# Key/value pieces of the last heads and the gate pieces placed anew in the weight stream; two pieces as plain float32

## The chip, the cores and the metric

The kernel runs on the 8 cores of one Trainium2 chip, each with its own instruction streams and no traffic between the cores. The metric is the device time of the slowest core in microseconds (us). Everything is float32 at the interface.

## The reference, cut to what matters

One layer of a hybrid encoder, for a prompt of 512 frames and for 64 new frames of a running stream with 1024 cached ones. D_MODEL is 2048, there are 8 heads of 128, D_ATTN and D_CONV are 1024.

```python
h = _rmsnorm(x, norm_g) * (1 + scale[:, None]) + shift[:, None]      # shift, scale, gate from silu(c) @ w_ada + b_ada
z = jnp.einsum('btd,de->bte', h, w_in)
q, k, v, f_logit, g_a, glu_in, g_b, m_a, m_b = jnp.split(z, _split_points(), axis=-1)
q = _rmsnorm(q.reshape(B, T, N_HEADS, HEAD_DIM), q_g)
k = _rmsnorm(k.reshape(B, T, N_HEADS, HEAD_DIM), k_g)
logf = jax.nn.log_sigmoid((f_logit + b_f).astype(jnp.float32))
...
y_a = attn * jax.nn.silu(g_a)          # attn: forgetting attention over 512 keys, or 1024 cached + 64 new
ga_lin, ga_gate = jnp.split(glu_in, 2, axis=-1)
u = ga_lin * jax.nn.sigmoid(ga_gate)
cv, new_buf = _depthwise_causal(u, buf0, conv_w, conv_b)             # 31 taps
cv = jax.nn.silu(_layernorm(cv, ln_g, ln_b))
y_b = cv * jax.nn.silu(g_b)
p_a = jnp.einsum('btc,cd->btd', y_a, w_oa)
p_b = jnp.einsum('btc,cd->btd', y_b, w_ob)
merged = jax.nn.sigmoid(m_a) * p_a + jax.nn.sigmoid(m_b) * p_b
out = jnp.einsum('btd,de->bte', merged, w_out)
x = x + gate[:, None] * out
```

## The kernel before

Seven cores take 74 prompt frames each, the eighth the 64 new ones. Every core needs keys and values of a window of 512 frames, so each works out `h` for its 512 slots (transposed, 16 tiles of 128 channels), the keys and values for all 512, and everything else for its own 74 rows (104 for the convolution's input). All weights go through every core: 338 pieces of 128 x 1024 floats (512 KB; 448 KB for the first 16 `kv0` pieces) are read from HBM by SyncE into a ring `w_raw` of 12 slots. The order of the pieces is written out in `make_plan`, and all engines walk through this one stream.

A product in float32 is made of three products in the reduced form fp32r: ScalarE writes the high part of a piece (`w_hi`, L719, `hi(n)`), VectorE the low part in place (`w_lo`, L929, `lo(n)`), and TensorE multiplies high by high, high by low and low by high. A slot is free for the next load when TensorE has used the piece twelve before (`w_used`; SyncE waits for it in `wait_used`). ScalarE and VectorE split ahead of TensorE: 7 split pieces (`LEAD`) before the first merge-gate chunk (`FIRST_M`), 4 (`LEAD_M`) from there, by the table `AHEAD`.

Kinds of pieces: `ada` (modulation, multiplied raw in the first stage, to about 160 us) and `kv0` (keys and values of heads 0 to 2 and keys of 3); `kv` h v r (head h, v = 0 keys, 1 values, half r of the contraction: 8 tiles x 3 = 24 matmuls of 512 columns); `chunk` name c q (512 columns c of a projection, eighth q of the contraction: 2 tiles x 3 = 6 matmuls of 512 columns; names q, ga, gl, gg, gb, and the merge gates ma, mb); `gate` (one tile of the output gate's weights: no TensorE, one VectorE instruction L942 on the raw piece, which adds to `gate_acc`); `pa` and `pb` (w_oa, w_ob) and `out` (w_out), 6 matmuls each. The order before: q(0); then nine chunks of 8 pieces, ga(0), gl(0), gg(0), q(1), ga(1), gl(1), gg(1), gb(0), gb(1), each with two `kv` pieces mixed in (after its pieces 3 and 7), the first eight also with four `gate` pieces; then ma and mb for four column blocks; pa and pb for four; out.

Each stage beside the pieces (a head's squares, norm, scores, softmax, turning, values; the convolution; layer norm; merge) stands in `make_plan` at a step of the stream: `at` puts it on an engine's list at step n, `pe` also adds its TensorE time, `follows(us, n)` and `begins(us, n)` find the step that lies so many us of estimated TensorE time later. Each engine works on step n's stages, then on the splits of `AHEAD[n]`; an engine blocked by a stage's wait holds back the splits behind it. The head chain is in this order: `k_square`, `k_sum`, `k_root`, `k_norm`, `k_join`, `scores` (2 to 3 matmuls per bank of PSUM), `score_max`, `exp`, turns of v and of the probabilities, `values`, `attend`; `keep_kv` copies a head's keys or values out of PSUM bank `B_KV`, which all `kv` pieces share. SyncE loads `past_k` and `past_v` of a head and stores k and v at such steps too.

The depthwise convolution is GpSimd's: 31 taps as multiply (L689) and add (L695) for each of two halves; a half can begin when `conv_in` has written `u` into `ext` (after gg(c), L1100). `channel_tiles` sums its result for the layer norm. At its end GpSimd adds the bias row to the output gate (L701) when `b_row` has landed. The merge gates' sigmoids go to `z_sig` and `nat` for c = 0 and to `m_sig` for the others, which lies over the memory of `past_k` and `past_v`, so they wait for the values of the last head. `chunk_bank` alternates between two PSUM banks while `kv` pieces are left and takes three after that (`TWO_BANKS`).

## Time and profile before

| | |
|---|---|
| median of 3 runs | 638.08 us (637.81 to 664.14) |
| the profiled execution, device time | 639.1 us |
| its span on the slowest core | 637.4 us (630.1 to 637.4 over the cores) |
| busy on that core | PE 593.2, DVE 473.8, ACT 369.2, POOL 184.5 us |
| moved by DMA | 192.53 MB, mean 302 GB/s |

The page and all rows are of the slowest core. PE is TensorE, DVE VectorE, ACT ScalarE, POOL GpSimd, SP SyncE. Where the views name L1481, L1462, L1498 and L1511, these are the matmuls of chunk, kv, pa/pb and out pieces. A busy time counts an instruction from start to end; matmuls overlap, so their spacing and not their duration is their price. "Idle before" is time that the engine stood still ahead of an instruction, and after the arrow stands what ended it.

### The profile page before, as it was taken

The numbers are of one execution on the slowest core, as the hardware profiler recorded it, in microseconds if no ns is written. First come the engines' busy times: TensorE is split into PE (matmuls) and PEld (weight loads), VectorE is DVE, ScalarE is ACT, GpSimd is POOL, SyncE is SP. The second block draws the span as 40 slices with busy tenths as digits, with TensorE's granted clock in tenths as the row PEclk, the third lists the DMA queues.
The fourth block names the chain that finished last, engine by engine and source line by source line (L and its number), as shares of the span: only waits on it lengthen the run. The fifth ranks groups of instructions, "written<-read, shape, count | busy, mean of one in ns | idle before, by whom it ended". The sixth has DMA issues, their size and how long they took to land.

```text
span 637.4 us, 8524 instructions; the slowest of 8 cores (630.1 to 637.4 us)
## 1 busy us (share of the span) xinstructions
PE 593.2 (93%) x3146; PEld 398.9 (63%) x3146; DVE 473.8 (74%) x498; ACT 369.2 (58%) x467; POOL 184.5 (29%) x147
## 2 busy tenths in 40 slices
PE   6469899999999999999999999999989999899986
PEld 4137666668576777776777777765555565556553
DVE  3523333347688777789999987977977887999786
ACT  5423333337666746474755637667658976676663
POOL 2000000000000000099999909999920002000000
PEclk9769999999999999999999999999989999799999
DMA  8999999999999999999999999979979999999991
GB/s 240 315 339 318 323 321 333 321 323 333 324 291 303 274 325 290 330 279 324 274 309 302 313 301 302 296 244 273 323 231 314 339 339 310 326 345 314 342 317 63
DMA packets 56937, 192.53 MB, mean 302 GB/s; under 512 B 9966, under 2 KB 10350, under 8 KB 56383
## 3 DMA queue, kind: packets, MB, share of 16 engines
q1 hardware_dynamic: 56896, 191.99, 95.1%
q8 instruction: 25, 0.41, 0.3%
q14 instruction: 16, 0.13, 0.1%
HBM read 190.62 MB, written 1.34 MB: 301 GB/s over the span
## 4 chain that ended last, share of the span: by engine, by line
PE 52%; DMA 24%; POOL 13%; DVE 5%; ACT 3%; SPq 2%; issue 1%; POOLq 0%; ACTq 0%; DVEq 0%
DMA w_raw<-in_w 20%; PE ps L1481 19%; PE ps L1462 11%; POOL acc L695 7%; POOL taps L689 6%; PE ps L1498 5%; PE ps L1292 5%; DVE w_lo L929 2%; DMA x_t<-in_x 2%; PE ps L1511 2%; PE ps L1399 2%; PE ps L1418 2%; PE ps L1263 2%; ACT w_hi L719 2%; DMA past_k<-in_past_k 1%
## 5 line engine op out<-in xcount | busy, mean ns | idle before, releaser
L929 DVE TENSOR_TENSOR w_lo<-w_raw,w_hi 128x1024 fp32r<-128x1024 f32 (+1 forms) x242 | 320.7, 1354 | 72.5 <-ACT w_hi L719 71.8
L719 ACT ACTIVATE w_hi<-w_raw 128x1024 fp32r<-128x1024 f32 (+1 forms) x242 | 248.1, 1048 | 131.2 <-DMA w_raw<-in_w 86.9
L689 POOL TENSOR_TENSOR taps<-ext,conv_w 128x296 f32<-128x296 f32 x62 | 80.4, 1298 | 285.0 <-DVE ext L1100 280.5
L1481 PE MATMUL ps<-w_hi,h_hi 128*74 128x512 f32 (+1 forms) x288 | 116.3, 404 | 2.6 <-DVE w_lo L929 2.5
L1481 PE MATMUL ps<-w_lo,h_hi 128*74 128x512 f32 (+1 forms) x288 | 113.6, 394 | 0.0
L1481 PE MATMUL ps<-w_hi,h_lo 128*74 128x512 f32 (+1 forms) x288 | 113.3, 393 | 0.0
L695 POOL TENSOR_TENSOR acc<-taps,acc 128x296 f32<-128x296 f32 x58 | 93.7, 1616 | 0.0
L1481 PEld LDWEIGHTS ps<-w_hi,h_hi 128*74 128x74 f32 (+1 forms) x288 | 43.1, 150 | 29.1 <-DVE w_lo L929 8.5
L1481 PEld LDWEIGHTS ps<-w_lo,h_hi 128*74 128x74 f32 (+1 forms) x288 | 43.0, 149 | 23.8 <-issue 0.5
L1462 PE MATMUL ps<-h_hi,w_hi 128*128 128x512 f32 x144 | 56.6, 393 | 0.0
L1462 PE MATMUL ps<-h_hi,w_lo 128*128 128x512 f32 x144 | 56.2, 390 | 0.0
L1462 PE MATMUL ps<-h_lo,w_hi 128*128 128x512 f32 x144 | 56.0, 389 | 0.0
L1481 PEld LDWEIGHTS ps<-w_hi,h_lo 128*74 128x74 f32 (+1 forms) x288 | 43.2, 150 | 20.0 <-issue 0.4
L1292 PE MATMUL ps<-h_hi,w_hi 128*128 128x512 f32 x112 | 46.0, 411 | 0.0
L942 DVE SCALAR_TENSOR_TENSOR gate_acc<-w_raw,c_silu,gate_acc 128x1024 f32<-128x1024 f32 x30 | 45.1, 1503 | 0.0
L1263 PE MATMUL ps<-w_raw,c_pad 128*32 128x256 f32 x512 | 37.7, 423 | 8.0 <-DMA w_raw<-in_w 7.9
L1292 PE MATMUL ps<-h_hi,w_lo 128*128 128x512 f32 x112 | 43.9, 392 | 0.0
L1292 PE MATMUL ps<-h_lo,w_hi 128*128 128x512 f32 x112 | 43.7, 390 | 0.0
L757 ACT ACTIVATE x_t<-x_t,shift_s,scale_c 128x448 f32<-128x448 f32 x16 | 12.1, 754 | 44.8 <-DVE scale_c L993 44.8
L971 DVE TENSOR_TENSOR h_lo<-x_t,h_hi 128x512 fp32r<-128x512 f32 x16 | 11.0, 688 | 35.1 <-PE ps L1302 32.7
L1263 PEld LDWEIGHTS ps<-w_raw,c_pad 128*32 128x32 f32 x512 | 15.6, 118 | 28.8 <-DMA w_raw<-in_w 16.4
L1462 PEld LDWEIGHTS ps<-h_hi,w_hi 128*128 128x128 f32 x144 | 27.0, 188 | 5.9
(193 smaller groups left out, 749.0 us busy)
## 6 DMA issues: line engine op xcount, KB each, us to landing
w_raw<-in_w SPq DMA_DIRECT2D x322, 512.0 KB, 9.1
w_raw<-in_w_kv SPq DMA_DIRECT2D x16, 448.0 KB, 10.9
past_v<-in_past_v SPq DMA_DIRECT2D x8, 576.0 KB, 6.6
x_t<-in_x SPq DMA_DIRECT2D x4, 1024.0 KB, 11.0
past_k<-in_past_k SPq DMA_DIRECT2D x8, 512.0 KB, 8.3
x_own<-in_x_own SPq DMA_DIRECT2D x4, 128.0 KB
out_y<-y_out SPq DMA_DIRECT2D x4, 128.0 KB
ext<-in_state SPq DMA_DIRECT2D x1, 416.0 KB, 11.4
```

The lines of the kernel that those rows point to most:

```text
L689: pool.tensor_tensor(taps[:, w % 2], ext[:, four, w:w + OWN], conv_w[:, four, w:w + 1].broadcast_to([P, HC, OWN]), ALU.mult).then_inc(conv ...
L695: pool.tensor_tensor(acc[:] if w < W else cv[:, four], taps[:, (w - 1) % 2], acc[:] if w > 1 else conv_w[:, four, W:W + 1].broadcast_to([P ...
L719: act.activation(w_hi[:, s % PARTS, 0:w], w_raw[:, n % RING, 0:w], ACT.Copy).then_inc(hi_ready, 1)
L929: dve.tensor_tensor(w_lo[:, n % RING, 0:w], w_raw[:, n % RING, 0:w], w_hi[:, s % PARTS, 0:w].bitcast(F32), ALU.subtract).then_inc(lo_ready, 1)
L942: ins = dve.scalar_tensor_tensor(out=dst, in0=w_raw[:, n % RING], scalar=c_silu[:, k:k + 1], in1=dst, op0=ALU.mult, op1=ALU.add)
L1263: mm = pe.matmul(ps[TC * j:TC * (j + 1), B_SS, 0:2 * P], c_pad[:, CK * q + kk], w_raw[:, n % RING, 2 * P * j:2 * P * (j + 1)], start=(q == ...
L1292: mm = pe.matmul(ps[:, j], w[:, P * j:P * (j + 1)], x[:, k], start=(k == 0 and m == 0), stop=(k == KT - 1 and m == 2))
L1399: mm = pe.matmul(ps[0:OWN, b, 0:n], qn[:, t], past_k[:, at - WIN:at - WIN + n] if at else kn[:], start=False, stop=True)
L1418: mm = pe.matmul(ps[0:OWN, B_AV, 0:P], p_t[0:n, j], v_tok[:, j] if j < ST else past_v[0:n, j - ST], start=(j == 0), stop=(j == KEY_T - 1))
L1462: mm = pe.matmul(ps[:, B_KV], w[:, P * kk:P * (kk + 1)], x[:, k], start=(k == 0 and m == 0), stop=(k == KT - 1 and m == 2))
L1481: mm = pe.matmul(ps[0:WIN - first, chunk_bank(name, c)], x[:, k, first:WIN], w[:, CW * kk:CW * (kk + 1)], start=(k == 0 and m == 0), stop= ...
L1498: mm = pe.matmul(ps[0:OWN, 2 * (j % 2) + b], x[:, k], w[:, CW * kk:CW * (kk + 1)], start=(k == 0 and m == 0), stop=(k == H - 1 and m == 2))
```

## The change

- The stream's order. The first three chunks (ga(0), gl(0), gg(0)) have three gate pieces instead of four; gl(1) has no key/value pieces; kv(6,0) moves from gl(1) to gg(1), kv(6,1) from gg(1) to gb(0), kv(7,0) from gb(0) to gb(1), which also has three gate pieces; the two pieces of kv(7,1) stand after ma(0) and after mb(0). The number of pieces of each kind is the same, and so is the order from ma(1) on. What is planned from these positions (heads 4 to 7, u(1), gb) moves along.
- `TWO_BANKS` is counted from the last kv piece, so ma(0) and mb(0) fall under it, and the banks of the later chunks are others; the waits of pa and pb for them are written anew.
- The merge gates' sigmoids for c > 0 are planned no earlier than two steps after the last values; the channel sums begin at ma(2), piece 1, and not at ma(1), piece 5.
- The last two pieces, out(3,6) and out(3,7), are not split. ScalarE makes a float32 copy `mg_f` of the last merged block (after `merged_low`), and TensorE multiplies it with the raw weights: 2 float32 matmuls per piece instead of 6.

```diff
--- before.py
+++ after.py
@@ -127,11 +127,12 @@
 
     stream += chunk("q", 0)
     later_keys = HEADS0 + 1
-    for own, (h, v), n in ((("ga", 0), (3, 1), 4), (("gl", 0), (4, 0), 4), (("gg", 0), (4, 1), 4),
-                           (("q", 1), (5, 0), 4), (("ga", 1), (5, 1), 4), (("gl", 1), (6, 0), 4),
-                           (("gg", 1), (6, 1), 4), (("gb", 0), (7, 0), 4), (("gb", 1), (7, 1), 0)):
-        stream += mixed(key_value(h, v), chunk(*own), n)
-    stream += [u for c in range(KT // HC) for name in ("ma", "mb") for u in chunk(name, c)]
+    for own, keys, n in ((("ga", 0), (3, 1), 3), (("gl", 0), (4, 0), 3), (("gg", 0), (4, 1), 3),
+                         (("q", 1), (5, 0), 4), (("ga", 1), (5, 1), 4), (("gl", 1), None, 4),
+                         (("gg", 1), (6, 0), 4), (("gb", 0), (6, 1), 4), (("gb", 1), (7, 0), 3)):
+        stream += mixed(keys and key_value(*keys), chunk(*own), n)
+    stream += mixed(key_value(H - 1, 1), chunk("ma", 0) + chunk("mb", 0), 0)
+    stream += [u for c in range(1, KT // HC) for name in ("ma", "mb") for u in chunk(name, c)]
     stream += [(name, j, r) for j in range(KT // HC) for name in ("pa", "pb") for r in range(H // CK)]
     last = HC // CK
     stream += [("out", j, q) for j in range(2) for q in range(PIECES - last)]
@@ -219,8 +220,6 @@
             n = follows(4, n)
             pe(n, 0.3, "turn", "gb", c)
             at("act", n + 1, "gate_cols", c)
-        if name in ("ma", "mb"):
-            at("act", n + 1, "merge_gate", name, c)
 
     start, squares, b, d = first + 1, first + 1, bias, first
     kept = {}
@@ -274,11 +273,13 @@
         at("dve", d + 1, "attend", t)
         start = b + 1
 
+    for name, c in [u[1:3] for u in stream if u[0] == "chunk" and u[3] == 0 and u[1] in ("ma", "mb")]:
+        at("act", max(where["chunk", name, c, PIECES - 1] + 1, d + 2 if c else 0), "merge_gate", name, c)
     n = max(follows(3, d + 1), where["chunk", "ma", 0, 0])
     pe(n, 0.5, "turn_attended")
     at("act", n + 1, "attended_high")
     at("dve", begins(1, n), "attended_low")
-    n = where["chunk", "ma", 1, 5]
+    n = max(where["chunk", "ma", 2, 1], follows(3, d + 1))
     at("dve", n, "channel_tiles", 0)
     n = follows(4, n)
     pe(n, 0.2, "channel_sum", 0)
@@ -317,10 +318,13 @@
 STREAM, PLAN = make_plan()
 STEPS = len(STREAM) + 2
 RAW_ONLY = ("ada", "gate")
-SPLIT = {}
+UNSPLIT = (len(STREAM) - 2, len(STREAM) - 1)
+USED, SPLIT = {}, {}
 for _n, _u in enumerate(STREAM):
     if _u[0] not in RAW_ONLY:
-        SPLIT[_n] = len(SPLIT)
+        USED[_n] = len(USED)
+        if _n not in UNSPLIT:
+            SPLIT[_n] = len(SPLIT)
 WHERE = {u: n for n, u in enumerate(STREAM)}
 KV0_PIECES = [n for n, u in enumerate(STREAM) if u[0] == "kv0"]
 FIRST = KV0_PIECES[-1] + 1
@@ -346,7 +350,7 @@
 
 def multiplied(n):
 
-    return SPLIT[n] + 1
+    return USED[n] + 1
 
 
 def chunk_done(name, c):
@@ -391,6 +395,7 @@
         y_out = sb("y_out", [OWN, D])
         mg_hi = sb("mg_hi", [P, KT, OWN], F32R)
         mg_lo = sb("mg_lo", [P, KT, OWN], F32R)
+        mg_f = sb("mg_f", [P, HC, OWN])
         mg = sb("mg", [OWN, CW])
         mg_a = sb("mg_a", [OWN, CW])
         mg_b = sb("mg_b", [OWN, CW])
@@ -529,6 +534,7 @@
         ch_summed = sem("ch_summed")
         ln_rooted, ln_scaled, ln_silued, yb_ready = sem("ln_rooted"), sem("ln_scaled"), sem("ln_silued"), sem("yb_ready")
         yb_hi_ready, yb_lo_ready = sem("yb_hi_ready"), sem("yb_lo_ready")
+        mg_f_ready = sem("mg_f_ready")
         m_evac, mg_ready, mg_turned, mg_hi_ready, mg_lo_ready, y_mult, y_ready = (
             sem(n) for n in ("m_evac", "mg_ready", "mg_turned", "mg_hi_ready", "mg_lo_ready", "y_mult", "y_ready"))
         dve_step = sem("dve_step")
@@ -904,6 +910,9 @@
                     j, = arg
                     act.wait_ge(mg_turned, j + 1)
                     act.activation(mg_hi[:, HC * j:HC * (j + 1)].rearrange("p j q -> p (j q)"), ps[:, B_SC + j % 2, 0:HC * OWN], ACT.Copy).then_inc(mg_hi_ready, 1)
+                    if j == KT // HC - 1:
+                        act.wait_ge(mg_lo_ready, j + 1)
+                        act.activation(mg_f[:].rearrange("p j q -> p (j q)"), ps[:, B_SC + j % 2, 0:HC * OWN], ACT.Copy).then_inc(mg_f_ready, 1)
 
             for n in range(FIRST, STEPS):
                 for s in PLAN["act"].get(n, []):
@@ -1448,7 +1457,11 @@
 
             def piece(n):
                 kind, *arg = STREAM[n]
-                pe.wait_ge(lo_ready, SPLIT[n] + 1)
+                if n in SPLIT:
+                    pe.wait_ge(lo_ready, SPLIT[n] + 1)
+                else:
+                    pe.wait_ge(*slot_landed(n))
+                    pe.wait_ge(mg_f_ready, 1)
                 if kind == "kv":
 
                     h, v, r = arg
@@ -1485,11 +1498,10 @@
                     j, r = arg
                     b = kind == "pb"
                     if r == 0:
+                        if j < 2:
+                            pe.wait_ge(m_ready, max([i - GATED + 1 for i, c in enumerate(CHUNKS) if i >= GATED and chunk_bank(*c) == 2 * j + b], default=1))
                         if j == 0:
-                            pe.wait_ge(m_ready, 2 * KT // HC - 2 + b)
                             pe.wait_ge(yb_lo_ready if b else ya_lo_ready, 1)
-                        if j == 1:
-                            pe.wait_ge(m_ready, 2 * KT // HC)
                         if j >= 2:
                             pe.wait_ge(m_evac, 2 * (j - 1))
                     for kk in range(CK):
@@ -1507,13 +1519,17 @@
                         pe.wait_ge(y_mult, j - 1)
                     for kk in range(CK):
                         k = CK * q + kk
-                        for m, (x, w) in enumerate(frames_first(n, (mg_hi, mg_lo))):
-                            mm = pe.matmul(ps[0:OWN, B_F + j % 2], x[:, k], w[:, CW * kk:CW * (kk + 1)],
-                                           start=(k == 0 and m == 0), stop=(k == KT - 1 and m == 2))
+                        if n in SPLIT:
+                            for m, (x, w) in enumerate(frames_first(n, (mg_hi, mg_lo))):
+                                mm = pe.matmul(ps[0:OWN, B_F + j % 2], x[:, k], w[:, CW * kk:CW * (kk + 1)],
+                                               start=(k == 0 and m == 0), stop=(k == KT - 1 and m == 2))
+                        else:
+                            mm = pe.matmul(ps[0:OWN, B_F + j % 2], mg_f[:, k - KT + HC], w_raw[:, n % RING, CW * kk:CW * (kk + 1)],
+                                           start=False, stop=(k == KT - 1))
                 mm.then_inc(w_used, 1)
 
             for n in range(FIRST, STEPS):
-                if n in SPLIT:
+                if n in USED:
                     piece(n)
                 for s in PLAN["pe"].get(n, []):
                     stage(*s)
```

## Rows read from the trace of the kernel before

**Rows 1.** Stretches: us, busy (x count) PE, PEld, DVE, ACT, POOL, PEclk, DMA share, GB/s.

```profile
182.00:266.00 84.00, 84.00 (x415) 62.25 (x414) 67.09 (x76) 49.69 (x64) 0.00 (x0) 1.00 0.98 298
...
314.00:366.00 52.00, 52.00 (x261) 39.27 (x260) 51.93 (x45) 29.47 (x37) 50.75 (x31) 1.00 0.98 309
366.00:423.00 57.00, 57.00 (x281) 42.06 (x280) 49.97 (x43) 36.16 (x44) 39.93 (x31) 1.00 0.93 293
...
450.00:480.00 30.00, 26.78 (x123) 16.54 (x122) 26.76 (x23) 17.61 (x21) 15.72 (x12) 0.94 0.86 273
...
510.00:539.00 29.00, 29.00 (x127) 17.85 (x126) 23.97 (x21) 20.55 (x21) 0.45 (x1) 1.00 0.98 326
539.00:606.00 67.00, 62.47 (x262) 36.75 (x261) 59.13 (x55) 44.38 (x47) 4.10 (x1) 0.95 1.01 331
```

**Rows 2.** Groups by line, VectorE: first two 182 to 266 us, last two 314 to 366.

```profile
L929 DVE TENSOR_TENSOR w_lo<-w_raw,w_hi 128x1024 fp32r<-128x1024 f32 x32 | 38.7, 1219 | 11.7 <-ACT w_hi L719 11.7
L942 DVE SCALAR_TENSOR_TENSOR gate_acc<-w_raw,c_silu,gate_acc 128x1024 f32<-128x1024 f32 x12 | 15.3, 1275 | 0.0
...
L929 DVE TENSOR_TENSOR w_lo<-w_raw,w_hi 128x1024 fp32r<-128x1024 f32 x20 | 32.0, 1629 | 0.0
L942 DVE SCALAR_TENSOR_TENSOR gate_acc<-w_raw,c_silu,gate_acc 128x1024 f32<-128x1024 f32 x8 | 13.5, 1686 | 0.0
```

**Rows 3.** TensorE in order of time (start, us), the first from the chain of waits.

```profile
505.49 19.65 PE ps L1481 x84
...
232.50 0.66 PE L1396 MATMUL ps<-g_rows,sel 128*74 128x512 f32 x3
...
234.98 0.46 PE L1481 MATMUL ps<-w_hi,h_hi 128*104 128x512 f32 x1
...
313.65 1.03 PE L1418 MATMUL ps<-v_tok,p_t 128*74 128x128 f32 x8
...
315.85 0.48 PE L1481 MATMUL ps<-w_hi,h_hi 128*104 128x512 f32 x1
...
447.94 0.45 PE L1481 MATMUL ps<-w_hi,h_hi 128*74 128x512 f32 x1 [0.17 <-DVE w_lo L929]
...
449.57 0.45 PE L1481 MATMUL ps<-w_hi,h_hi 128*74 128x512 f32 x1
```

**Rows 4.** VectorE in order of time, in gg(1).

```profile
340.43 5.11 DVE L929 TENSOR_TENSOR w_lo<-w_raw,w_hi 128x1024 fp32r<-128x1024 f32 x3
```

**Rows 5.** GpSimd in order of time, between the convolution's halves.

```profile
364.40 1.63 POOL L695 TENSOR_TENSOR cv<-taps,acc 128x296 f32<-128x296 f32 x1
382.00 1.34 POOL L689 TENSOR_TENSOR taps<-ext,conv_w 128x296 f32<-128x296 f32 x2 [15.97 <-DVE ext L1100]
383.30 0.69 POOL L695 TENSOR_TENSOR acc<-taps,conv_w 128x296 f32<-128x296 f32 x1
```

**Rows 6.** Waits of TensorE: three rows in order of time, the last of waits.

```profile
467.52 0.55 PE L1355 MATMUL ps<-ch_sum,ones 128*128 128x74 f32 x2 [2.89 <-DVE ch_sum L1169]
...
538.55 4.54 POOL L701 TENSOR_TENSOR gate_acc<-gate_acc,b_row 1x2048 f32<-1x2048 f32 x1 [72.30 <-DMA b_row<-in_b_gate]
...
544.24 0.71 PE L1498 MATMUL ps<-w_hi,ya_hi 128*74 128x512 f32 x1 [3.88 <-DVE w_lo L929]
...
PE ps L1511 <- DVE y_gated L1214: 2.4, 1, 2.4
```

**Rows 7.** ScalarE's split, 545 to 628 us (group by line).

```profile
L719 ACT ACTIVATE w_hi<-w_raw 128x1024 fp32r<-128x1024 f32 x51 | 53.8, 1059 | 22.4 <-DMA w_raw<-in_w 21.9 <-PE ps L1511 0.2
```

**Rows 8.** The gate sum, float32 of 512 columns: by line (ns min/median/max), then in time.

```profile
L1437 PE MATMUL ps<-gate_acc,ones x8: 590/592/592, 554.0 to 573.9; 128*74 128x512 f32 x8
...
553.98 1.02 PE L1437 MATMUL ps<-gate_acc,ones 128*74 128x512 f32 x2
```

**Rows 9.** The tail: VectorE's last splits and TensorE's last wait.

```profile
626.03 4.62 DVE L929 TENSOR_TENSOR w_lo<-w_raw,w_hi 128x1024 fp32r<-128x1024 f32 x4
...
627.30 0.45 PE L1511 MATMUL ps<-w_hi,mg_hi 128*74 128x512 f32 x1 [0.84 <-DVE w_lo L929]
```

## The prediction, made before the run

> **What bounds the kernel now.** I read the stretches first. From 182 to 423 us TensorE is busy the whole time, while the DMA engines' share is 0.98, 0.98 and 0.93: they run behind TensorE and are stopped now and then by the ring of 12 slots [rows 1]. VectorE is not far off: 67 of 84 us before the convolution starts on GpSimd, but 51.93 of 52 us in 314 to 366, beside it. Its split of a weight piece (L929) takes 1.22 us without the convolution and 1.63 with it, a gate piece (L942) 1.28 and 1.69 [rows 2]. Then TensorE's share falls: it has holes in 450 to 480 (DMA share 0.86) and from 539 on [rows 1]. In 545 to 628 ScalarE's split waits 21.9 us for landings [rows 7]: there the transfers set the pace. So three stages: TensorE-bound to about piece 226, a patchy middle, a DMA-bound end. Where the patches come from is in the timelines: TensorE idle 2.9 us for the sums that wait for the end of the convolution, 3.9 us for a split on VectorE, till 544.24, right after GpSimd's 4.5 us for the gate bias, 2.4 us for VectorE's residual, which stands behind a split in its queue [rows 6].
>
> **Prices.** 84 matmuls in 19.65 us are 0.23 us each [rows 3]: a chunk, pa, pb or out piece (6) costs TensorE 1.39 us, a key/value piece (24) 5.5 us. Scores of a head take 2.5 us (232.50 to 234.98), values 2.2 us (313.65 to 315.85) [rows 3]; I take 0.3 us for turning v and 0.5 us for the probabilities, estimates from their 4 and 9 short transposes. A piece of 0.524 MB at 326 to 331 GB/s [rows 1] lands every 1.6 us. Per piece, then, the transfer is dearer than a chunk's matmuls and far cheaper than a key/value piece's.
>
> **The change, on TensorE's clock.** The order of the stream is the same up to q(0). Both kernels have 226 pieces before ma(1)'s first one, which TensorE starts at 449.57 us [rows 3]; key/value work moves later, but none of it past that piece. TensorE never waits from 182 to 423, so moving matmuls inside it brings nothing by itself; only two small stages of head 7 (turn of v, probabilities: 0.8 us) move past 226. Apart from that, the end of stage one can only come earlier by the waits for VectorE just before it, where a piece takes 1.63 us (447.94 to 449.57) for 1.39 us of work [rows 3]: over three such pieces 0.7 us. The start of stage two is thus 449.6 - 0.8 - 0.7 = 448.1 us, plus whatever the new order makes TensorE wait.
>
> *The new wait.* gl(1) now has no key/value pieces: 12 pieces, for which TensorE needs 8 x 1.39 + 2.5 + 0.3 = 13.9 us after the values of head 3, from 315.85 to 329.8. VectorE still has 8 splits and 4 gates, 8 x 1.63 + 4 x 1.69 = 19.8 us, beside the head's own steps (about 5 us), and it is already full there [rows 1, 2]. Before, it finished the first kv split of gg(1) at 345.5 (340.43 + 5.11) [rows 4]. Two splits fewer on the way to it, 3.3 us, against small steps of head 4 that come later now, put it between 342 and 343.5. TensorE would want it at 329.8 + 4 x 1.39 + 0.5 + 2.2 = 338.1. It waits some 5 us in gl(1) and the first half of gg(1). In gb(0) and gb(1) VectorE has 20 splits, now 7 gates instead of 4, and about 9 us of head work: 32.6 + 11.8 + 9 = 53.4 us; TensorE has 16 x 1.39 + 4 x 5.5 + about 7 = 51.2 us. And the break of the convolution, 366 to 382 [rows 5], shrinks, since u(1) is turned after fewer key/value pieces. I put 3.5 us more of waiting there, so 8.5 us in all; bounds 2 us (VectorE keeps its lead from the lighter first blocks) and 23 us (rival 1). In ma(0) and mb(0) the two pieces of kv(7,1) cover VectorE: 16 x 1.39 + 11 + 5.4 for values 6, scores 7 and turns = 38.6 us of TensorE, against 18 splits (29.3 us) and some 5.5 us of steps. Stage two starts at 448.1 + 8.5 = 456.6.
>
> The three gates that leave the first blocks run under the convolution in gb(1) now: 3 x (1.69 - 1.28) = 1.2 us, inside the 11.8. VectorE's split is 0.41 us longer beside the convolution [rows 2], while a short step of GpSimd takes 0.69 us [rows 5]. The Trainium skill, "SBUF — State Buffer", section "Who interferes with whom", says that a VectorE instruction with two SBUF inputs and a GpSimd instruction that reads SBUF shut each other out for the whole instruction, by a lock. By that rule, with GpSimd always queued, each of the 53 splits and gates from gl(1) to gb(1) would wait up to 0.69 us and not 0.41, up to 15 us in all on top of my sum, which is rival 1; the trace's mean over 20 splits is against it.
>
> *What the middle and the end give back.* From 449.57 to 633.1 TensorE has 112 pieces (155.7 us), values 2.2, turning and two sums about 1.3, four gate sums and four turns of the merged block 4.7: 163.9 of 183.5 us. 19.6 us are waits and slow clock. Afterwards:
> - The convolution's second half starts when u(1) is written, now after kv(6,0) and ahead of kv(6,1): near 369 instead of 382 [rows 5], and ends near 455; the sums are moved to ma(2). The 2.9 us, and the clock that fell with it (0.94 in 450 to 480 [rows 1]), go: about 4.5 us.
> - TensorE reaches 226 seven us later, while the ring keeps the transfers up to ten pieces ahead. It then needs 66.7 + 0.8 + 2.2 + 1.3 = 71.0 us for the 48 pieces to pa(0) and the stages among them, and reaches pa(0) near 530 with some waits; the transfers need 48 x 1.6 = 77, but have their ten pieces of lead. So TensorE and not the landing sets the time there, and splits are ready early. The 3.9 us behind the bias add (with slow clock after, 0.95 in 539 to 606 [rows 1]), the 2.4 us residual wait, and some 3 us of landing waits mostly go.
> - ScalarE's stops for tables and SiLU stay, and merges on VectorE (88% busy in 539 to 606 [rows 1]) leave some: I keep 5.5 us of the 19.6. Bounds: 2 and 19.6.
>
> *Merge gates.* Moved behind the values and to other PSUM banks: the same 8 sigmoids. They are hidden by four pieces of lead (5.6 us); if that cover is gone each costs about 1 us on TensorE.
>
> *The last two pieces in plain float32.* Four matmuls of 512 columns instead of twelve. The gate sum is such a one: two records of 0.59 us in 1.02 us, so 0.43 apart, 0.86 us per matmul [rows 8]. 4 x 0.86 = 3.44 against 12 x 0.23 = 2.79: 0.65 us more when TensorE is the last to be free, which the tail shows even before: from 627.30 on it runs four pieces without a gap [rows 9]. If the landing were last, skipping 1.06 us of ScalarE's split [rows 7] and 1.2 of VectorE's would, less the 0.65, give about 1.5 us back. I take +0.65. The extra copy on ScalarE stands behind merged_low, about 1.5 us, hidden by the lead.
>
> **Sum.** Stage one: -0.7 - 0.8 + 8.5 = +7.0. After: -14.1 (19.6 to 5.5) + 0.8 + 0.65 = -12.65. Together -5.7 us: last matmul at 627.4, span 637.4 to 631.7. Transfers allow it: with 8 pieces ahead at 530, 55 remain, 88 us and 1.8 for x_own, last landing 620. The profiled run was 639.1 us, the median of the runs 638.1: I forecast 638.1 - 5.7 = 632.4.
>
> **Rivals.**
> 1. *VectorE takes it all* (slower). If under the longer, unbroken convolution each of the 53 splits and gates from gl(1) to gb(1) has to let a whole GpSimd step of 0.69 us pass, 1.22 + 0.69 = 1.91 us instead of 1.63, the wait is 8.5 + 53 x 0.28 = 23 us, time 647. It decides from 14 us of waiting, 0.11 us more per instruction. For it: VectorE at 51.93 of 52 [rows 1]. Against: TensorE did keep up there. 12%.
> 2. *The transfers still set the end* (about nothing, 636 to 640). The first blocks have three gate pieces fewer per same TensorE time, so the DMA engines idle more before 266 and less later; if the ring's idle time is only moved, the last landing stays where it is, about 628 (the last split ends at 626.03 + 4.62 = 630.65 [rows 9], less 1.2 and 1.06), and only 1.5 us of the split saved in the tail is left: 637. For it: 21.9 us of landing waits [rows 7]. Against: the shares 0.93 and 0.86 [rows 1] are idle time that TensorE's lateness caused. 20%.
> 3. *More than I say.* Waiting 5 us, later waits 2 us: 632.4 - 3.5 - 3.5 = 625.4, with the transfers' 620 + 2 + 4.3 as floor: 619 to 626. 13%.
> Forecast (626 to 636): 55%.
>
> Range: rival 3's lower end to the mild part of rival 1: 625 to 641. About 2% (12.8 us) is what a measurement of this kernel tells from no change, so faster means under 625.3, slower over 650.9: 12%, 86%, 2%.
>
> **What would show it.** TensorE idle <- w_lo in 325 to 350 (5 us) and a start of ma(1) near 456; if that is under 451, the new wait was wrong. VectorE at 100% from 280 to about 420. GpSimd's second half starting near 369, no wait for ch_sum. pa(0) near 530 and no wait after the bias add over 1 us; landing waits of ScalarE after 545 under 10 us, or rival 2 holds. Last piece: four float32 matmuls about 0.86 us apart. A granted clock under 1.0 in 325 to 350 would make it worse than said.

## The result, and the profile after

The changed kernel takes 646.33 us (median of 4 runs, 645.55 to 647.77) against 638.33 us for the kernel before on the same chip: ratio 1.0129, 95% interval 1.0112 to 1.0146. It is 1.3% slower, where 632.4 us, 0.9% faster, was forecast. The profiled execution took 647.77 us, its span is 646.1 us on core 1; before it was core 1 too, with 637.4 us.

To see where the time went, cut each core's timeline at the first matmul of four chunks. Medians over the eight cores, in us, with core 1 (the slowest) behind them (q, ga, gl, gg, gb, ma, mb and pa are the names of the chunks, "gl(1)" is the second chunk of gl):

| stretch on TensorE | before | after | core 1 before | core 1 after |
|---|---|---|---|---|
| start of q(0) | 162.2 | 163.1 | 161.8 | 163.9 |
| q(0) to gl(1) | 153.3 | 153.4 | 154.1 | 160.8 |
| gl(1) to ma(1) | 133.7 | 144.2 | 133.7 | 144.0 |
| ma(1) to pa(0) | 78.2 | 72.7 | 78.1 | 72.7 |
| pa(0) to the last matmul | 101.0 | 100.8 | 105.4 | 100.3 |

On core 1 that is +2.1, +6.7, +10.3, -5.4 and -5.1: +8.6 us, the last matmul at 641.7 and not 633.1. On every core the stretch from gl(1) to ma(1) is 9 to 13 us longer (133.7 to 133.9 before, 143.1 to 146.2 after), and on every core ma(1) to pa(0) is 3 to 6 us shorter. Behind pa(0) the median has not moved.

The stretches of core 1 after the change, in the columns of [rows 1]:

```profile
266.00:314.00 48.00, 48.00 (x234) 33.83 (x233) 38.84 (x38) 25.93 (x38) 33.77 (x25) 0.96 0.87 275
314.00:366.00 52.00, 46.69 (x222) 32.75 (x222) 50.79 (x39) 27.65 (x34) 50.70 (x33) 1.00 0.95 303
366.00:423.00 57.00, 52.86 (x254) 37.88 (x253) 52.77 (x47) 35.00 (x43) 46.11 (x33) 1.00 0.86 285
450.00:480.00 30.00, 30.00 (x142) 19.83 (x141) 24.85 (x22) 18.73 (x24) 19.67 (x14) 1.00 0.78 248
510.00:539.00 29.00, 27.09 (x119) 16.60 (x118) 24.05 (x23) 28.40 (x37) 0.00 (x0) 1.00 1.00 333
539.00:606.00 67.00, 63.82 (x281) 38.52 (x280) 61.73 (x59) 45.89 (x52) 5.16 (x1) 1.00 1.00 330
```

TensorE (first number behind the length) stood idle for 0.55 us in all from 182 to 423 before (in 266 to 314; the prediction read none); after the change it has 46.69 of 52 and 52.86 of 57. From 450 to 480 it is full, with the clock at 1.00, as forecast. But the DMA share of those 30 us fell from 0.86 [rows 1] to 0.78: TensorE comes later, so it frees the ring's slots later. The waits themselves, TensorE's of core 1 from 160 to 650 us (us in total, times, the longest):

```profile
PE ps L1494 <- DVE w_lo L938: 7.0, 5, 1.8
PE ps L1387 <- DVE y_a L1168: 5.1, 3, 2.9
PE ps L1510 <- DVE w_lo L938: 3.2, 2, 1.7
PE ps L1387 <- DVE sq_lo L1127: 3.1, 1, 3.1
PE ps L1494 <- DVEq L1102: 1.4, 1, 1.4
PE ps L1524 <- DVE y_gated L1223: 1.3, 1, 1.3
PE ps L1359 <- DVE nat L1116: 1.1, 1, 1.1
PE ps L1524 <- DVE w_lo L938: 0.5, 1, 0.5
```

L1494 is the chunks' matmul, L1387 the first one of `k_sum`. The forecast had named splits as the only new wait; the second row it had not: `k_sum` waiting for VectorE's `attend` (`y_a`). TensorE's timeline has the places:

```profile
265.46 0.47 PE L1387 MATMUL ps<-sq_hi,ones_r 128*128 128x512 f32 x1 [2.90 <-DVE y_a L1168]
...
341.46 0.48 PE L1494 MATMUL ps<-w_hi,h_hi 128*104 128x512 f32 x1 [1.80 <-DVE w_lo L938]
344.96 0.48 PE L1494 MATMUL ps<-w_hi,h_hi 128*104 128x512 f32 x1 [1.26 <-DVE w_lo L938]
350.10 0.48 PE L1494 MATMUL ps<-w_hi,h_hi 128*104 128x512 f32 x1 [1.74 <-DVE w_lo L938]
...
391.06 0.47 PE L1387 MATMUL ps<-sq_hi,ones_r 128*128 128x512 f32 x1 [1.67 <-DVE y_a L1168]
```

The 4.8 us at 341 to 350 are the 5 us forecast for gl(1) and gg(1). VectorE had no slack there. Its two large groups in 314 to 366, core 1:

```profile
L938 DVE TENSOR_TENSOR w_lo<-w_raw,w_hi 128x1024 fp32r<-128x1024 f32 x20 | 33.9, 1724 | 0.0
L951 DVE SCALAR_TENSOR_TENSOR gate_acc<-w_raw,c_silu,gate_acc 128x1024 f32<-128x1024 f32 x9 | 15.3, 1702 | 0.0
```

No split and no gate piece was waited for (the last number is the idle time ahead of them), and so it is on all eight cores from gl(1) to the start of gb(0): apart from `past_k` (below), VectorE never stood still for a landing or a high part. In this kernel the waits of gl(1) and gg(1) are VectorE's, as forecast.

The waits for `y_a` come from the plan. `follows` and `begins` place `k_sum` a number of estimated microseconds behind the squares; in the old order that put `k_sum(3)` at step 124 and `values(1)` at step 129. With one gate piece fewer in each of ga(0), gl(0) and gg(0), both fall on step 126, `k_sum` directly behind `values`. It has to wait for `attend` of the head just multiplied, and `attend` stands on VectorE behind the splits up to eight places ahead. `k_sum(6)` and `k_sum(7)` fell on the same steps as `values(5)` and `values(6)`. VectorE's one standstill in 314 to 366, which core 1 did not have before ([rows 1]: 51.93 of 52 us):

```profile
336.12 1.85 DVE L938 TENSOR_TENSOR w_lo<-w_raw,w_hi 128x1024 fp32r<-128x1024 f32 x1
339.14 0.65 DVE L1140 TENSOR_TENSOR kn<-kn,past_k 128x448 f32<-128x448 f32 x1 [1.17 <-DMA past_k<-in_past_k]
```

`k_join(5)` waits for `past_k` of its head (1.1 to 3.2 us on seven of the eight cores), which SyncE can load only after `scores(4)`, and which then stands behind weight pieces in the queue.

### The profile page after: what moved, and what is told of

Its sections match the earlier page's. It is cut to its first block, busy times and chain, and to the rows that moved or that the text cites. A ratio compares the mean times of both kernels' runs of the same rounds, so it can differ in the third digit from the quotient of the medians.

```text
span 646.1 us, 8516 instructions; the slowest of 8 cores (636.4 to 646.1 us)
## 1 busy us (share of the span) xinstructions
PE 593.2 (92%) x3142; PEld 398.6 (62%) x3142; DVE 469.6 (73%) x496; ACT 369.1 (57%) x469; POOL 185.9 (29%) x147
## 4 chain that ended last, share of the span: by engine, by line
PE 55%; DMA 22%; DVE 10%; SPq 5%; issue 4%; ACT 3%; DVEq 0%; ACTq 0%
PE ps L1494 22%; DMA w_raw<-in_w 21%; PE ps L1475 11%; DVE w_lo L938 6%; PE ps L1510 4%; PE ps L1524 4%; PE ps L1301 4%; SPq L578 2%; PE ps L1408 2%; ACT w_hi L725 2%; DVE gate_acc L951 2%; SPq L629 2%; PE ps L1272 2%; DMA past_k<-in_past_k 1%; PE ps L1427 1%
## 5 line engine op out<-in xcount | busy, mean ns | idle before, releaser
L938 DVE TENSOR_TENSOR w_lo<-w_raw,w_hi 128x1024 fp32r<-128x1024 f32 (+1 forms) x240 | 314.1, 1345 | 78.4 <-ACT w_hi L725 77.8
L725 ACT ACTIVATE w_hi<-w_raw 128x1024 fp32r<-128x1024 f32 (+1 forms) x240 | 242.9, 1046 | 120.9 <-DMA w_raw<-in_w 81.0
L695 POOL TENSOR_TENSOR taps<-ext,conv_w 128x296 f32<-128x296 f32 x62 | 84.9, 1371 | 288.2 <-DVE ext L1109 283.6
L1494 PE MATMUL ps<-w_hi,h_hi 128*74 128x512 f32 (+1 forms) x288 | 116.7, 405 | 8.6 <-DVE w_lo L938 7.0
L1494 PE MATMUL ps<-w_lo,h_hi 128*74 128x512 f32 (+1 forms) x288 | 114.2, 397 | 0.0
L1494 PE MATMUL ps<-w_hi,h_lo 128*74 128x512 f32 (+1 forms) x288 | 114.1, 396 | 0.0
L701 POOL TENSOR_TENSOR acc<-taps,acc 128x296 f32<-128x296 f32 x58 | 87.2, 1503 | 0.0
L1494 PEld LDWEIGHTS ps<-w_hi,h_hi 128*74 128x74 f32 (+1 forms) x288 | 43.4, 151 | 33.4 <-DVE w_lo L938 12.3
L1494 PEld LDWEIGHTS ps<-w_lo,h_hi 128*74 128x74 f32 (+1 forms) x288 | 43.2, 150 | 24.1 <-issue 1.1
L1475 PE MATMUL ps<-h_hi,w_lo 128*128 128x512 f32 x144 | 56.2, 390 | 0.0
L1494 PEld LDWEIGHTS ps<-w_hi,h_lo 128*74 128x74 f32 (+1 forms) x288 | 43.3, 151 | 20.8 <-issue 0.9
L951 DVE SCALAR_TENSOR_TENSOR gate_acc<-w_raw,c_silu,gate_acc 128x1024 f32<-128x1024 f32 x30 | 46.7, 1557 | 0.0
L763 ACT ACTIVATE x_t<-x_t,shift_s,scale_c 128x448 f32<-128x448 f32 x16 | 12.1, 755 | 44.1 <-DVE scale_c L1002 44.1
```

What stands on the lines that cost most here:

```text
L695: pool.tensor_tensor(taps[:, w % 2], ext[:, four, w:w + OWN], conv_w[:, four, w:w + 1].broadcast_to([P, HC, OWN]), ALU.mult).then_inc(conv ...
L701: pool.tensor_tensor(acc[:] if w < W else cv[:, four], taps[:, (w - 1) % 2], acc[:] if w > 1 else conv_w[:, four, W:W + 1].broadcast_to([P ...
L725: act.activation(w_hi[:, s % PARTS, 0:w], w_raw[:, n % RING, 0:w], ACT.Copy).then_inc(hi_ready, 1)
L938: dve.tensor_tensor(w_lo[:, n % RING, 0:w], w_raw[:, n % RING, 0:w], w_hi[:, s % PARTS, 0:w].bitcast(F32), ALU.subtract).then_inc(lo_ready, 1)
L951: ins = dve.scalar_tensor_tensor(out=dst, in0=w_raw[:, n % RING], scalar=c_silu[:, k:k + 1], in1=dst, op0=ALU.mult, op1=ALU.add)
L1475: mm = pe.matmul(ps[:, B_KV], w[:, P * kk:P * (kk + 1)], x[:, k], start=(k == 0 and m == 0), stop=(k == KT - 1 and m == 2))
```

## The experiments

Each ratio is to the kernel before on the same chip, with its 95% interval. "Stage" is the median over the cores of gl(1) to ma(1), "tail" that of ma(1) to the last matmul: 133.7 and 179.2 before, 144.2 and 174.3 after. They come from one profiled execution each, not all on the same chip, so a difference of 1 us between two of them is not a finding.

**The order alone.**

```diff
-UNSPLIT = (len(STREAM) - 2, len(STREAM) - 1)
+UNSPLIT = ()
```

> The new order with the last two pieces split as before. Theory A (all of the loss lies in the new order, and the float32 tail costs its 0.65 us because TensorE is the last to be free): 645.7 us against 646.3. Rival (the landing is last in the tail, so the tail edit saves about 1.5 us): 647.8.

Measured: 1.0130 (1.0102 to 1.0159), the ratio of the whole change (1.0129). All of the loss is the order's. The interval is too wide to tell the two theories on the tail apart; the next run does.

**The float32 pieces alone**, the other half, put on the kernel before.

> The old order with the last two pieces in plain float32. Theory A: 0.65 us more than before, 639.0. Rival (the landing is last): 1.5 us less, 636.8.

Measured: 1.0002 (0.9982 to 1.0023), which leaves out the rival's 1.5 us less (0.9977). From the start of out(3,4) to the last matmul TensorE takes 6.40 us instead of 5.76: +0.64 us. The eight records of the changed kernel's own profile:

```profile
638.13 3.60 PE L1527 MATMUL ps<-w_raw,mg_f 128*74 128x512 f32 x8
```

Two records a matmul, 3.6 us for four: 0.9 us each (0.86 forecast). The edit costs what was said, and is too small to be seen in the time.

**`k_sum` one step or more behind `values`**, on the changed kernel:

```diff
+        while t and any(s[0] == "values" for m in (n,) for s in stages["pe"].get(m, [])):
+            n += 1
         pe(n, 0.5, "k_sum", t)
```

> The changed kernel, with the three sums of squared keys (heads 3, 6 and 7) that the new plan puts on TensorE directly behind a head's values one step later. Theory B (a part of the loss is that each such sum waits for VectorE's attend of these values, 0.5 to 2.9, 1.7 and 0.6 us): each wait is shorter by up to a piece, 1.39 us; together about 2.5 us less, 643.8. Theory A (VectorE beside the convolution is the limit and the order of stages is not): the time saved is waited for at the next split, 646.3 within 0.5.

Measured: 1.0054 (1.0035 to 1.0074), against 1.0130 for the order alone on the same chip: 0.76% or 4.9 us, with both intervals somewhere from 2 to 8 us; theory B said 2.5. q(0) to gl(1) fell from 156.4 to 153.2 us, the stage from 145.3 to 143.4. Of the waits for `y_a` 0.9 us is left on core 1. About half of the loss is therefore a side effect, two stages that came to stand on one step.

**Only kv(7,1) moved**: gl(1) keeps its two key/value pieces, gb(1) has none.

```diff
-(("ga", 1), (5, 1), 4), (("gl", 1), None, 4),
-(("gg", 1), (6, 0), 4), (("gb", 0), (6, 1), 4), (("gb", 1), (7, 0), 3))
+(("ga", 1), (5, 1), 4), (("gl", 1), (6, 0), 4),
+(("gg", 1), (6, 1), 4), (("gb", 0), (7, 0), 4), (("gb", 1), None, 3))
```

> The changed kernel with only kv(7,1) moved: kv(6,0), kv(6,1) and kv(7,0) are back in gl(1), gg(1) and gb(0), so that gb(1) and not gl(1) has no key/value pieces; gates, planning rules and tail are those of the change. Theory A (the empty gl(1) under the convolution, where VectorE has no lead, makes the 12 us of waiting): the wait at gg(1) is gone, gl(1) to ma(1) takes about 137 us instead of 144, the later gains stay but the convolution ends near 466 as before: 636 to 640. Rival (any lateness of key/value work costs the same, wherever the empty chunk is): 644 to 647.

Measured: 1.0012 (0.9996 to 1.0029), theory A: stage 136.9 us, against 145.3 with the whole order on this chip: the unbroken gl(1) costs some 8 us of stage. With `k_sum` apart as well, here and in all runs below by the wider rule that it stands behind every `values` of its own step and the two before:

> The kernel with only kv(7,1) moved behind ma(0) and mb(0), and with k_sum(3) no longer directly behind the values of head 1 (one step or more later). Theory A (the two losses are separate, each a wait of TensorE for VectorE): TensorE reaches gl(1) at 315 to 318 us on every core instead of 319 to 325, and the time is 0.4 to 0.8% under that of the kernel with the last head alone moved, so 0.993 to 0.997 of the kernel before. Rival B (what TensorE wins ahead of gl(1) is lost again, because VectorE then is later behind TensorE and the transfers set the end): 1.000 to 1.002 of the kernel before, as without the edit.

Measured: 0.9985 (0.9963 to 1.0008), gl(1) at 311.7 to 315.7 us, stage 138.1, tail 173.6. Nineteen pieces in a row without a key/value piece stand now in gb(1) and ma(0) instead, three of them gates, and 2.8 us of waiting for splits appear there on core 3. The interval doesn't tell theory A from B.

**The gate bias on TensorE.** In the kernel before GpSimd's add at 538.55 [rows 6] is taken out, and each gate sum gets a second matmul:

```diff
-pe.matmul(..., ones[:, 0:OWN], gate_acc[:, ...], start=True, stop=True)
+pe.matmul(..., ones[:, 0:OWN], gate_acc[:, ...], start=True, stop=False)
+pe.matmul(..., ones[0:1, 0:OWN], b_row[:, ...], start=False, stop=True)
```

> The kernel before, with GpSimd's add of the gate bias row (4.5 us, on one partition) taken out; TensorE adds the row instead, one more float32 matmul of one partition by 512 columns behind each of the four gate sums. Theory A (the 3.9 us that TensorE waits till 544.24 for a split comes from VectorE standing still beside that add): the wait goes, VectorE's split there takes 1.2 us, the four extra matmuls cost up to 0.86 us each but lie where landings are waited for: time -2 to -4 us, ratio 0.994 to 0.997. Rival B (the landings set the end from 539 on, the wait is hidden): wait gone from that place, idle time of ScalarE for landings up by as much, ratio 0.999 to 1.002. Rival C (the extra matmuls count): +1 to +3 us, 1.002 to 1.005.

Measured: 0.9999 (0.9984 to 1.0013), the time of rival B. The 3.9 us wait of [rows 6] is gone, as theory A said of its cause. What remains is on its slowest core, core 4, the 67 us of [rows 1]'s last stretch, its matmuls for the row, and ScalarE's split from 545 to 628 us, the stretch of [rows 7]:

```profile
539.00:606.00 67.00, 65.97 (x277) 37.38 (x276) 57.56 (x58) 45.56 (x49) 0.00 (x0) 1.00 1.00 331
```
```profile
L1435 PE MATMUL ps<-b_row,ones 1*74 1x512 f32 x8 | 4.3, 617 | 0.0
```
```profile
L715 ACT ACTIVATE w_hi<-w_raw 128x1024 fp32r<-128x1024 f32 x51 | 53.4, 1058 | 19.8 <-DMA w_raw<-in_w 18.4 <-PE ps L1509 1.1
```

DMA share 1.00, 331 GB/s, and 18.4 us of landing waits where there were 21.9 [rows 7]; in the median of the cores 17.1 against 17.8. Rival B had said that they would grow by the wait that went, which they did not. A wait of TensorE taken out behind 539 us did not move the end. That the landings hold it is what the full DMA engines point to; no run here loosens them alone. The changed kernel shows the same from 545 to 637 us:

```profile
L725 ACT ACTIVATE w_hi<-w_raw 128x1024 fp32r<-128x1024 f32 x56 | 57.9, 1056 | 18.6 <-DMA w_raw<-in_w 18.5
```

**Three taps instead of 31**, in the changed kernel and in the kernel before, so that VectorE works alone nearly all the time:

> The changed kernel with 3 of the 31 taps of the convolution (28 taps in each half are left out, so y_b is not the reference's). Theory A (TensorE's waits between gl(1) and ma(1) come from VectorE, whose split takes 1.63 us beside GpSimd and 1.22 alone): the stretch from gl(1) to ma(1) falls from 144 to 146 us to 134 to 137 us, the waits for w_lo at 341 to 350 vanish, and the time falls by 9 to 14 us, to about that of the kernel before with the same taps left out (ratio between the two 0.998 to 1.006). Rival B (the order itself makes the waits: in 12 pieces without a key/value piece VectorE falls behind even when GpSimd is quiet, as the attend and k_sum waits do): the stretch stays above 141 us, and the distance to the kernel before with 3 taps stays 1.0 to 1.5%.

> The kernel before with 3 of the 31 taps of the convolution (28 taps in each half are left out, so y_b is not the reference's): the control for the changed kernel with the same edit. Both theories: the stretch from gl(1) to ma(1) stays near 133.5 us, since TensorE did not wait there; the wait for the channel sums (2.9 us) and the split's lateness before 450 go; what the DMA engines allow decides how much of it reaches the end: -2 to -6 us, ratio 0.990 to 0.997.

Measured: changed kernel 1.0108 (1.0073 to 1.0142), kernel before 0.9929 (0.9901 to 0.9957). Rival B holds: without the convolution the two are as far apart as with it or further (1.8%, with all taps 1.3%). The old order's stage is 133.0 and its tail falls from 179.2 to 173.4 us, a little more than the whole change gave. The new order's stage is 143.6, only 0.6 us less than with all taps. But the two halves of the stage say more than their sum (medians in us):

| stretch on TensorE | before | after | before, 3 taps | after, 3 taps |
|---|---|---|---|---|
| gl(1) to gb(0) | 56.2 | 50.5 | 56.2 | 45.6 |
| gb(0) to ma(1) | 77.5 | 94.1 | 76.8 | 98.3 |

With the quick split the same matmuls of gl(1) and gg(1) took 4.9 us less, which is about the 5 us that the forecast had put there. So VectorE's split beside GpSimd did make that wait. The 4.9 us were lost again in gb(0) and gb(1), where the next limit shows. TensorE's waits from 160 to 470 us on core 1 of the changed kernel with 3 taps:

```profile
PE ps L1388 <- DVE y_a L1169: 7.6, 3, 5.3
PE ps L1495 <- DVE w_lo L939: 3.8, 3, 2.6
```

and VectorE ahead of them:

```profile
325.90 1.21 DVE L939 TENSOR_TENSOR w_lo<-w_raw,w_hi 128x1024 fp32r<-128x1024 f32 x1
333.26 0.63 DVE L1141 TENSOR_TENSOR kn<-kn,past_k 128x448 f32<-128x448 f32 x1 [6.14 <-DMA past_k<-in_past_k]
```

VectorE, with time to spare, runs up to the next landing sooner and waits there: 6.14 us for `past_k`, with every split of gg(1) queued behind, and from gl(1) to gb(0) 2.9 to 5.6 us on each core for high parts, which wait for landings in turn; with all taps it was none. And `k_sum(6)` waits 5.3 us for an `attend` that stands behind splits of pieces that have just landed.

**Both waits taken away.** `k_sum` is planned later than any `values` of the two steps before, and `k_join(5)` five steps later:

```diff
+        join = n + 5 if t == 5 else n
-        at("dve", n, "k_join", t)
-        at("sp", n + 2, "store_k", t)
+        at("dve", join, "k_join", t)
+        at("sp", join + 2, "store_k", t)
```

> The changed kernel with k_sum moved away from the values (as in the run with k_sum apart) and k_join of head 5 five steps later, so that VectorE splits three more pieces before it stands at the wait for past_k. Theory A (part of TensorE's wait in the first pieces of gg(1) is VectorE's own standstill of 1.0 to 3.2 us for the landing of past_k of head 5, the rest is its slower split beside GpSimd): VectorE's wait there is gone on every core, TensorE's waits between 325 and 350 fall from 3.5 to 5 us to 2 to 3 us, gl(1) to ma(1) takes 140 to 142 us, ratio to the kernel before 1.001 to 1.004 (1.0054 without the edit). Rival B (VectorE is short of time there whatever it waits for): TensorE's waits stay above 3.5 us and the ratio within 1.004 to 1.007.

Measured: 1.0043 (1.0016 to 1.0069), on the border of the two theories' ranges; the traces are theory A's: no wait for `past_k` on VectorE between 325 and 350 us, and some 1.8 us of TensorE waits there on seven of the eight cores where 3.5 to 5 had been. The stage is 141.6. The wait shows in new dress further on (core 2, 290 to 470 us):

```profile
PE ps L1497 <- DVEq L1105: 2.4, 1, 2.4
PE ps L1362 <- DVE nat L1119: 2.1, 1, 2.1
PE ps L1497 <- DVE w_lo L941: 1.8, 1, 1.8
```

The same with 3 taps:

> The kernel of the run before with 3 of the 31 taps of the convolution (28 taps in each half are left out, so y_b is not the reference's). Theory A (three causes and no fourth: k_sum behind values, the wait for past_k, VectorE's split beside GpSimd): with all three gone TensorE runs from gl(1) to ma(1) as in the kernel before, 133 to 135 us (141 to 145 with 3 taps alone), and the ratio is at most that of the kernel before with 3 taps (0.993), 0.988 to 0.994. Rival B (the order costs TensorE something else, such as slow clock or landings): over 138 us, ratio 0.997 and more.

Measured: 1.0016 (0.9995 to 1.0036), stage 141.7: rival B, and still 8 us more than the old order's 133.0. Of the three suspects the split beside GpSimd and the wait for `past_k` are gone. The third is not: `k_sum(6)` stands three steps behind `values(5)` now and still waits 2.8 to 4.6 us for `attend` on every core. The stretches of core 2 of this kernel, in the columns of [rows 1], and below them those of the kernel before with 3 taps, core 2:

```profile
315.00:330.00 15.00, 15.00 (x69) 10.37 (x68) 11.26 (x14) 8.08 (x10) 0.00 (x0) 1.00 1.01 321
330.00:350.00 20.00, 18.74 (x95) 13.27 (x94) 15.44 (x15) 10.30 (x13) 0.00 (x0) 1.00 1.00 313
350.00:370.00 20.00, 19.81 (x97) 14.59 (x96) 14.85 (x18) 13.85 (x18) 0.00 (x0) 1.00 1.00 316
370.00:390.00 20.00, 15.40 (x70) 11.08 (x69) 16.44 (x14) 12.51 (x14) 7.34 (x6) 0.91 0.99 330
```
```profile
315.00:330.00 15.00, 15.00 (x71) 10.83 (x70) 9.72 (x12) 8.29 (x10) 0.00 (x0) 1.00 0.95 305
330.00:350.00 20.00, 20.00 (x103) 14.87 (x102) 15.75 (x17) 9.81 (x14) 0.00 (x0) 1.00 0.99 301
```

VectorE has a quarter of its time free and the DMA engines have none: share 1.00 for 75 us. In these 75 us VectorE waits 14.1 us for high parts and ScalarE 26.3 us for landings. So with VectorE relieved it is the transfers that hold the stage, in the part of the program that the forecast had called TensorE-bound. The old order with 3 taps stands below with shares nearly as high and no wait at all, so the share alone does not tell. What tells is how long a piece has landed when TensorE begins with it. For the first piece of kv(6,0) this is 11.4 us in the kernel before (median of the cores), 5.9 after the change, and 2.4 here, while its high and low part alone take 1.06 and 1.22 us. The end of the chain is TensorE's longest wait there, and VectorE just before it:

```profile
380.92 0.77 PE L1391 MATMUL ps<-sq_hi,ones_r 128*128 128x512 f32 x1 [4.60 <-DVE y_a L1172]
```
```profile
375.56 1.57 DVE L942 TENSOR_TENSOR w_lo<-w_raw,w_hi 128x1024 fp32r<-128x1024 f32 x1 [0.71 <-ACT w_hi L729]
377.05 1.71 DVE L955 SCALAR_TENSOR_TENSOR gate_acc<-w_raw,c_silu,gate_acc 128x1024 f32<-128x1024 f32 x1
378.68 1.83 DVE L942 TENSOR_TENSOR w_lo<-w_raw,w_hi 128x1024 fp32r<-128x1024 f32 x1
380.43 0.34 DVE L1172 SCALAR_TENSOR_TENSOR y_a<-ps,stat_inv,y_a 74x128 f32<-74x128 f32 x1
```

The waits are not the whole of the 8 us. TensorE stands idle from gl(1) to ma(1) for 4.3 to 7.4 us on the eight cores. On the three cores whose granted clock stayed at 1.00 the stage takes 137.6 to 139.3 us, on the five with a mean of 0.97 to 0.99 it takes 141.2 to 142.5. With the idle time taken off that is 133.3 to 133.6 and 135.0 to 137.5, so the fallen clock (0.91 in the last line of core 2) costs another 1.5 to 4 us there. The changed kernel itself has 7.9 to 11.1 us of idle time in the stage and a mean clock of 0.98 to 1.00.

**kv(7,1) earlier in ma(0) and mb(0)**, on the kernel with only that head moved and `k_sum` apart:

> The kernel with the last head alone moved and k_sum apart (0.9985 of the kernel before), with the two pieces of kv(7,1) earlier: behind the second piece of ma(0) and behind the second piece of mb(0), not at the ends of these chunks. TensorE waited 3.4 us at 421 to 429 for VectorE, which had to split twelve chunk pieces in a row. Theory A: a key/value piece (5.5 us) after six such pieces gives VectorE its time, the waits fall to 1 us or less, ma(1) starts at 447 to 449 instead of 450 to 454, and half of it or more reaches the end: 0.994 to 0.998. Rival B (the transfers set the end): stage one shorter, the landing waits after 545 longer, 0.998 to 1.001.

Measured: 1.0046 (1.0024 to 1.0068), neither theory: slower than both. The waits for splits fell to 0.7 us, but the turn of gb(1) now waits 3.2 us for VectorE's `nat` (core 0), and the stage grew from 138.1 to 140.0, in part because head 7's turns of v and of the probabilities now stand inside it: the plan of the small stages moved again.

**Three gate pieces out of gl(1) and gg(1)**, on the kernel with `k_sum` and `k_join` later:

```diff
-(("ga", 0), (3, 1), 3), (("gl", 0), (4, 0), 3), (("gg", 0), (4, 1), 3), ... (("gl", 1), None, 4), (("gg", 1), (6, 0), 4)
+(("ga", 0), (3, 1), 4), (("gl", 0), (4, 0), 4), (("gg", 0), (4, 1), 4), ... (("gl", 1), None, 2), (("gg", 1), (6, 0), 3)
```

> The kernel of the run with k_sum apart and k_join of head 5 later (1.0043 of the kernel before), with three gate pieces moved from gl(1) (4 to 2) and gg(1) (4 to 3) back to ga(0), gl(0), gg(0) (4 each, as in the kernel before). Theory A (in gl(1), which has no key/value piece, both VectorE and the transfers have more pieces to deliver than TensorE's time allows; each gate piece there costs VectorE 1.7 us and the ring 1.6 us of landing): three fewer up to kv(6,0), 4.8 to 5.1 us, so TensorE's waits between 325 and 350 go from 1.7 to under 0.5 us, the wait for the u gate at 363 (2.3 us) falls to under 1 us, gl(1) to ma(1) takes 136 to 139 us instead of 140 to 143, ratio 0.998 to 1.002. Rival B (a gate piece costs the same wherever it stands: earlier pieces make TensorE wait before gl(1)): gl(1) starts 1 to 2 us later, ratio 1.003 to 1.006.

Measured: 0.9963 (0.9949 to 0.9978), faster than both kernels and below theory A's range. The stage is 136.2 (136.0 to 136.9 over the cores, 141.6 before this edit), tail 173.3. TensorE's waits from 160 to 470 us on core 7, the slowest:

```profile
PE ps L1390 <- DVE sq_lo L1130: 1.6, 2, 1.1
PE ps L1497 <- DVE w_lo L941: 1.1, 1, 1.1
PE ps L1478 <- DVE w_lo L941: 0.6, 1, 0.6
PE ps L1497 <- DVEq L1105: 0.6, 1, 0.6
PE ps L1362 <- DVE nat L1119: 0.3, 1, 0.3
```

Three pieces that need no TensorE, 1.6 MB, were worth 5.4 us of stage: TensorE's idle time there went from 5.1 to 7.4 down to 2.7 to 3.7 us, and the granted clock is 1.00 on all eight cores, where it was 0.99 on six of them. 4.6 of the 5.4 us came between gl(1) and gb(0) (48.7 to 44.1), 0.5 of them a `k_sum` that left it. The edit relieves VectorE (three gates) and the ring (three landings) together. In the kernel that it was made on, VectorE waited only 0 to 1.6 us for high parts in that stretch and was busy otherwise. But the first piece of kv(6,0) had landed just 3.2 us before TensorE began with it (5.4 after the edit), and its high and low part take 1.06 and some 1.5 to 1.7 us. So both suppliers were at their limit there, and no run relieves one without the other.

## Why the prediction was wrong, step by step

Two steps failed. One took 14.1 of 19.6 us back behind ma(1), where the float32 tail and a moved stage left 12.65 in the sum: the median core got 4.9, core 1 10.5. The other sized the new waits ahead of it: the forecast put the end of stage one 7.0 us later, and the stretch from gl(1) alone became 10.5 us longer. 646.33 us lies outside the range of 625 to 641 and close to rival 1's 647, by chance: rival 1 wanted splits of 1.91 us and 23 us of waiting, and the trace has 1.72 us and 7.9 to 11.1.

- *"The order of the stream is the same up to q(0)", and nothing lost before gl(1).* Wrong on some cores, and on the one that ends last: +6.7 us on core 1, of which 2.90 stand in one wait of `k_sum(3)`. In the median of this execution it is nothing (153.3 and 153.4). Another 3.1 us of core 1 are a wait at 173.6, ahead of the first moved piece, so not the order's; the kernel before had 157.9 us on its core 3 as well. On the chip of the first four runs the new order took 156.4 us here, and moving `k_sum` gave 3.2 us back in the median. The step costed the moved pieces and not the stages that the plan places by them. A stage that falls behind another one's wait is a moved stage too.
- *The new wait, 8.5 us, 5 of them before gg(1)'s key/value piece.* Place, cause and size of the 5 us were right: 4.8 us at 341 to 350, behind a VectorE that was never idle for a piece, and 4.9 us gained between gl(1) and gb(0) when its split was quick. The rest was too small. From gl(1) to ma(1) core 1 has 9.9 us of waits: splits 5.2, `attend` 2.2, the u gate 1.4, gb 1.1; and on seven of the eight cores the granted clock fell as well (mean 0.98 to 0.99), for which the sum has no term. Beside the convolution a split took 1.72 us after the change, 1.63 before. The Trainium skill says in "SBUF — State Buffer", section "Who interferes with whom", that a VectorE instruction with two SBUF inputs and a GpSimd instruction that reads SBUF exclude each other. The traces have the split longer beside GpSimd (1.72 us, 1.22 without), by less than a whole short GpSimd step of 0.69 us.
- *What was left out of that step* is the other supplier. The 18 pieces of gl(1) and gg(1) ahead of kv(6,0), gates included, land in 18 x 1.6 = 28.8 us, by the prediction's own price; TensorE wants them in 12 x 1.39 + 2.5 + 0.3 + 0.5 = 20.0 us. The ring's lead has to make up 9 us, more than five pieces. Measured from landing to use, the lead fell from 16.5 us at the first piece of gl(1) to 5.9 at kv(6,0). In the changed kernel that was still enough, and VectorE was last; with VectorE relieved it was not (2.6 us with 3 taps, 2.4 with the other two edits as well, 3.2 with those two alone). "They run behind TensorE" [rows 1] is true of a mean over a stretch, not of 18 pieces.
- *The middle gives back 4.5 us through the earlier end of the convolution.* The gain was there, the way was not: GpSimd's second half began at 384.54 us on core 1, later than before (382) and not at 369. No wait for `ch_sum` came because the sums were moved to ma(2), twelve pieces behind their old place. ma(1) to pa(0) fell by 5.5 us in the median, with the clock at 1.00 in 450 to 480. The kernel before with 3 taps has the same gain (72.4 us).
- *TensorE comes late, so the transfers have a lead, and 3.9, 2.4 and 3 us of waits behind pa(0) go.* Wrong, and on the median core this is the larger half of the miss. pa(0) to the last matmul is 101.0 us before and 100.8 after; in all the kernels of this study the median lies between 99.2 and 102.9. A ring passes TensorE's lateness on to the transfers: its slots come free when TensorE has used them. The share of 0.78 in 450 to 480 is that. The bias add still cost 3.2 us of TensorE waits, `y_gated` 1.3, the landings 18.5 us of ScalarE's time (under 10 was the sign asked for). That is rival 2's mechanism, which had 20%; its own price (637) was made without the losses ahead of it. That the landings fix these 100 us is argued from the DMA share of 1.00, not shown by a run that changes them alone.
- *19.6 us of waits and slow clock, 14.1 of them to be had.* The sum was read on core 1, the slowest one, whose ma(1) to the end took 183.5 us; the other seven took 177.6 to 182.4. Core 1 did gain 10.5 us, the median core 4.9. The slowest core changes from execution to execution, so its extra is no reserve that a change can draw on.
- *Float32 tail +0.65 us*: +0.64 measured.
- *Merge gates hidden*: no wait on them appears.

On core 1 the forecast missed 2.1 us ahead of q(0), 6.7 up to gl(1), 3.3 in the stage and 2.2 behind ma(1): 14.3 us, the distance between -5.7 and +8.6. On the median core the 8 us behind ma(1) are the larger part.

## What to carry to other kernels

When pieces move through a ring, add up supply and demand over the run of pieces that becomes dense, for each supplier on its own (landing, split, the stages queued between), and compare with the lead; an average share says nothing about it. When relieving one supplier does not shorten the stage, look at its parts before calling that supplier innocent: here the first half got 4.9 us shorter and the second lost it to the next supplier. Pieces that the bottleneck engine doesn't need (here gate pieces) belong where its work per piece is long. And after any move, list the small stages that the planner has placed anew: two that fall on one step can cost more than the pieces.
